# Moving one wait for constants on TensorE, and the order of the last attention steps on three engines

## The edit

Three things are moved. On PE, the wait for `in_const` goes from in front of the third query/key block to in front of the first `spread`. In PE's loop, `turn_o(g - CARRY)` goes from behind `values(g)` to in front of it, and now also runs in the last step, so that head 5 is turned in the loop. On ACT and DVE, `o_hi` and `o_lo` go from the front part of the step to just before `squares_of_o(g)` and `copy_o(g)`, and the roots and the scaling of head 5 come earlier in steps 29 and 30. No instruction is added or dropped.

```diff
--- before.py
+++ after.py
@@ -604,23 +604,23 @@
             for g in range(STEPS):
                 if g % NT == 3 and g // NT + 2 < H:
                     stage_bias(g // NT + 2)
-                if g > CARRY:
-                    o_hi(g - CARRY - 1)
                 if g + 2 < STEPS:
                     exps(g + 2, 0)
                 if g < CARRY and g % 2:
                     evict_qk(KC + 3 + g // 2, SSQ)
                 if g + 2 < STEPS:
                     exps(g + 2, 1)
+                if g == 29:
+                    root_of_o(5, 7)
                 if g <= CARRY + 2 and g % 2 == 0:
                     sa.split_hi(act, 0, KC + 3 + g // 2 + AHEAD)
                 if g + 1 < STEPS:
                     evict_turned(g + 1)
+                if g >= 27:
+                    o_hi(g - 27)
                 squares_of_o(g)
                 if g == 20:
                     root_of_o(0, 5)
-                if g == 29:
-                    root_of_o(5, 7)
             root_of_o(7, 8)
             for h in range(5, H):
                 o_hi(h)
@@ -944,6 +944,7 @@
             pe.wait_ge(ones_done, 1)
             for k in range(KC):
                 rms_sum(0, k)
+            pe.wait_ge(in_const, 16)
             pe.wait_ge(rstd_done, 1)
             spread(rstd, RB)
             for k in range(KC):
@@ -1021,7 +1022,6 @@
             for half in range(2):
                 qk_part(KC + 1, 1, half)
             pe.wait_ge(v_out, 2 * NT)
-            pe.wait_ge(in_const, 16)
             qk_part(KC + 2, SSQ, 0)
             scores(0)
             scores(1)
@@ -1034,15 +1034,14 @@
                     qk_part(KC + 3 + g // 2, SSQ, g % 2)
                 if g + 1 < STEPS:
                     turn(g + 1)
+                if g >= CARRY:
+                    turn_o(g - CARRY)
                 values(g)
-                if CARRY <= g < STEPS - 1:
-                    turn_o(g - CARRY)
 
             def last_heads(k):
                 if k == 4:
                     turn_o(H - 1)
 
-            turn_o(H - 3)
             turn_o(H - 2)
             pe.wait_ge(o_copied, STEPS - 1)
             two_products(6, 0, 4, lambda k: KC, sa, last_heads)
@@ -1589,8 +1588,6 @@
             for g in range(STEPS):
                 if g + 1 < STEPS:
                     combined(g + 1)
-                if g > CARRY:
-                    o_lo(g - CARRY - 1)
                 if g + 2 < STEPS:
                     biased(g + 2)
                 if g <= CARRY + 3 and g % 2:
@@ -1601,10 +1598,13 @@
                     roots_of_o(0, 5, 1)
                 if g in (22, 23, 24, 25, 26):
                     scale_o(g - 22)
-                copy_o(g)
                 if g == 30:
                     roots_of_o(5, 7, 2)
                     scale_o(5)
+                if g >= 27:
+                    o_lo(g - 27)
+                copy_o(g)
+                if g == 30:
                     scale_o(6)
             roots_of_o(7, 8, 3)
             scale_o(7)
```

## The computation

```python
sh1, sc1, g1, sh2, sc2, g2 = jnp.split(silu(c) @ ada_w + ada_b, 6)
h = rmsnorm(x, norm_mix) * (1 + sc1) + sh1
q, k, v = split(h @ w_in, 3)                    # 8 heads; q and k hold two halves of 64, v has 128
s1 = q1 @ k1.T / 8 - slope[head] * |pos_q - pos_k|
s2 = q2 @ k2.T / 8 - slope[head] * |pos_q - pos_k|
a = softmax(s1) - lam * softmax(s2)
o = rmsnorm(a @ v, subln) * 0.8
x = x + g1 * (o @ w_out)
```

## Baseline

| | |
|---|---|
| median of three runs | 2006.31 us (2004.75 to 2006.94) |
| the profiled execution | 2004.75 us |
| its span in the trace | 2003.0 us |
| PE busy | 1873.6 us, 94% |
| DVE busy | 1198.8 us, 60% |
| ACT busy | 904.9 us, 45% |
| share of PE in the chain that ended last | 83% |

### One profiled run, no edit

One profiled execution on the slowest core, in us unless ns is written; L12 is line 12 of the kernel. 1 busy time (PEld: TensorE's weight loads), 2 busy tenths in 40 slices (PEclk: granted clock), 3 DMA queues, 4 the chain that ended last, 5 costly groups with the idle time before them and its releaser, 6 DMA issues.

```text
span 2003.0 us, 26494 instructions
## 1 busy us (share of the span) xinstructions
PE 1873.6 (94%) x8578; PEld 1470.3 (73%) x8578; DVE 1198.8 (60%) x1842; ACT 904.9 (45%) x1373; POOL 200.9 (10%) x249
## 2 busy tenths in 40 slices
PE   7999897899999689899899999999997699999999
PEld 5777577788888477666678888887674578888887
DVE  6777774689888551433446666422699546666422
ACT  3566622387888442333334444312565434444311
POOL 0000001122222000211000000000476000000000
PEclk8999996799999798755889999999999789999999
DMA  9422132699999411100113232322121113232321
GB/s 397 159 95 95 53 127 117 233 367 379 375 375 365 175 55 68 36 0 0 42 54 105 93 105 88 112 94 84 43 73 53 43 54 106 93 105 90 111 94 63
DMA packets 72783, 259.11 MB, mean 129 GB/s; under 512 B 10256, under 2 KB 10384, under 8 KB 71440
## 3 DMA queue, kind: packets, MB, share of 16 engines
q1 hardware_dynamic: 67536, 247.78, 34.4%
q0 software_dynamic: 4608, 8.40, 1.1%
q10 hardware_dynamic: 576, 2.10, 0.3%
HBM read 254.04 MB, written 12.58 MB: 133 GB/s over the span
## 4 chain that ended last, share of the span: by engine, by line
PE 83%; DVE 7%; issue 5%; ACT 2%; DMA 1%; DVEq 0%; SPq 0%; POOL 0%; ACTq 0%; POOLq 0%
PE ps L918 18%; PE ps L919 17%; PE ps L920 17%; PE ps L1100 3%; PE ps L1102 3%; PE ps L1101 3%; PE ps L979 1%; DVE ps L2037 1%; PE ps L1120 1%; PE ps L1121 1%; PE ps L1122 1%; PE ps L1289 1%; PE ps L1307 1%; PE ps L1000 1%; PE ps L1156 1%
## 5 line engine op out<-in xcount | busy, mean ns | idle before, releaser
L918 PE MATMUL ps<-h_hi,w_hi 128*128 128x512 f32 x1248 | 500.0, 401 | 11.8 <-DVE h_lo L1470 7.8
L919 PE MATMUL ps<-h_lo,w_hi 128*128 128x512 f32 x1248 | 490.1, 393 | 0.0
L920 PE MATMUL ps<-h_hi,w_lo 128*128 128x512 f32 x1248 | 489.8, 392 | 0.0
L117 DVE TENSOR_TENSOR w_lo<-raw,w_hi 128x1024 fp32r<-128x1024 f32 x212 | 266.5, 1261 | 217.6 <-ACT w_hi L112 212.3
L112 ACT ACTIVATE w_hi<-raw 128x1024 fp32r<-128x1024 f32 x212 | 221.5, 1050 | 197.5 <-PE ps L920 162.5
L918 PEld LDWEIGHTS ps<-h_hi,w_hi 128*128 128x128 f32 x1248 | 237.0, 190 | 88.2 <-issue 40.0
L920 PEld LDWEIGHTS ps<-h_hi,w_lo 128*128 128x128 f32 x1248 | 236.6, 190 | 50.8
L919 PEld LDWEIGHTS ps<-h_lo,w_hi 128*128 128x128 f32 x1248 | 237.0, 190 | 49.3 <-issue 1.9
L1980 DVE SCALAR_TENSOR_TENSOR tmp<-ps,param,tmp 128x511 f32<-128x511 f32 (+1 forms) x176 | 131.9, 749 | 136.9 <-ACT tmp L814 124.9
L156 DVE TENSOR_TENSOR w_lo<-ring,w_hi 128x1024 fp32r<-128x1024 f32 x128 | 149.9, 1221 | 31.1 <-ACT w_hi L152 31.0
L814 ACT ACTIVATE tmp<-ps,param 128x512 f32<-128x512 f32 x88 | 68.8, 781 | 182.7 <-PE ps L920 182.7
(11 more groups left out here) (302 smaller groups left out, 2789.6 us busy)
## 6 DMA issues: line engine op xcount, KB each, us to landing
ring<-in_w_m SPq DMA_DIRECT2D x192, 512.0 KB, 5.5
raw<-in_w_b SPq DMA_DIRECT2D x180, 512.0 KB, 3.5
raw<-in_w_a SPq DMA_DIRECT2D x32, 512.0 KB, 3.8
ada_late<-in_ada_b SPq DMA_DIRECT2D x32, 512.0 KB, 4.5
ada<-in_ada_a SPq DMA_DIRECT2D x8, 1024.0 KB, 17.2
y_tok<-y_dram SPq DMA_DIRECT2D x8, 512.0 KB, 6.7
x<-in_x SPq DMA_DIRECT2D x2, 1024.0 KB, 5.7
h_dram<-h_tok ACTq DMA_DIRECT2D x4, 512.0 KB, 3.4
```

What stands on the lines that cost most here:

```text
L117: dve.tensor_tensor(self.lo[:, s, :], self.raw[:, s, :], self.hi[:, s, :].bitcast(F32), ALU.subtract).then_inc(self.lo_done, 1)
L918: pe.matmul(dst, hi, a_hi, start=first, stop=False, skip_group_check=True)
L919: pe.matmul(dst, hi, a_lo, start=False, stop=False, skip_group_check=True)
L920: return pe.matmul(dst, lo, a_hi, start=False, stop=last, skip_group_check=True)
```

## On the chip

Change in run time: +1.5%.

The changed kernel is slower: 2035.11 us (median of four runs, 2034.40 to 2039.02) against 2005.53 us for the kernel before in the same session; the ratio is 1.0154, 95% interval 1.0139 to 1.0169, about 31 us; the two medians are 29.6 us apart. The traced execution of the changed kernel took 2037.88 us, its span is 2036.1 us.

A forecast was written before the change was run, and what follows sets the result against it. PE, busy 94%, was taken as the bound, with gaps at the start and the end of attention. The late wait (+13.8) and the ring (+14) gave +27.8: 2032.6 us, 2034 as median; range 2022 to 2041 us.

The forecast's parts named there:

- The landing: Start of the kernel: the 809 KB of late constants land at 28.2 us, bounds 24.7 and 31.3.
- The spread: Start, on PE: the spread takes 1.6 us after the constants land; first V product at 33.2 us, +13.8.
- No catching up: From the first V product to 226 us: PE has no gap, so the start's +13.8 us delay stays.
- The ring: Attention steps 26 to 31: PE, VectorE and ScalarE wait on each other in rounds of 8.1 us; +9.3 at full clock.
- The closing chain: End of attention, last turn to output projection: about 6.3 us at full clock, some 2 us more at half clock.
- the third edit: End of attention: turn_o ahead of values, said to undo the 1.7 us that earlier biases give back in step 27.
- The gain of the biases: Steps 27 to 29: biases ahead of h_lo shorten each round by 1.7 us, 5 us in all, without the ring.
- The clock: End of attention: low clock adds 1.2 to 1.6 us in each of three rounds, raising +9.3 to +14 us.
- The signs: Expected trace: PE idle 12 to 28 us, clock 0.50, V at 33, turn_o waits 4 to 6, projection near 284 us.
- An early landing: Rival at the start: constants there by 14 us, only the end of attention costs, 2020 us; chance 4%.
- a ring that doesn't form: Rival at the end of attention: moves gain 1.7 us in each of three steps, -5 us, total 2015 us; chance 4%.
- The warm ring: Rival at the end of attention: rounds stay at full clock, +9.3 us, total 2029 us; chance 22%.

The follow-up runs named there:

- the second trace of before: The unchanged kernel traced once more: one run, 2006.93 us; its output projection starts at 254.36 us, against 256.21 in the first trace.
- the wait alone: Kernel before with only the wait for in_const moved in front of the first spread: ratio 1.0054 (1.0034 to 1.0074), median 2019.74 against 2005.90 us.
- that edit put back: Changed kernel with the in_const wait at its old place and TensorE's old order, ScalarE's and VectorE's orders new: 1.0039 against the kernel before, 8 us.
- the kernel with h_lo alone: Kernel before with only VectorE's o_lo call moved to just ahead of copy_o: ratio 0.9976, 5 us faster; measured again, 0.9979.
- the added matmuls: Changed kernel with the in_const wait at its old place, plus 24 unread matmuls ahead of turn_o in each of steps 27 to 29: 1.0065 against the kernel before.
- the end of attention alone: Changed kernel with the in_const wait back at its old place, only the last attention steps reordered: 1.0089 (1.0073 to 1.0104) against the kernel before, 18 us.

## Looking back

### Why the prediction was right, point by point

It said 2034 us, the median is 2035.11; the change is +27.8 forecast, 30 to 31 measured. Both terms and what makes them are in the traces. That the total came within about 1 us is in part luck: up to the projection the delay is 28.5 us against the one trace of before and 30.4 against the other.

- **The landing.** 28.2 us was interpolated between two neighbours; it is 27.8. The order of issue held. The Trainium skill (DMA: Bandwidth & Descriptors, Two DMAs through the same engine are not ordered) was weighed as a way to an earlier landing; both places of the transfer that were tried landed in their turn, at 27.8 and by 16.8 us. What it forbids, to count on that without a semaphore, isn't tested by this.
- **The spread.** 1.6 us was taken between 1.16 and twice that; it took 2.08 (27.86 to 29.94; VectorE starts at 29.98). The chain from rb_kept to V was 3.37 us, for 3.3 in the sum. Together +13.96 against +13.8. The long idle time is not what made the spread slow, or not alone: in the second trace of before it took 2.08 us too, at 14.11 us behind an idle stretch of 1.61, and V started at 19.73.
- **No catching up.** Shown by the wait alone: 13.3 or 13.8 us in step 26 against the two traces of before, 12.1 or 13.9 at the projection.
- **The ring.** Its members and its length hold: 9.2 us for a round worked out as 8.1 at full and some 9.4 at half clock, 10.4 with the split of a weight block, 11.1 with the table load. The trace follows the sum step by step: from one pair of exponentials to the next it is 9.45 and 10.40 us (246.90, 256.35, 266.75), from there to the last turn (276.42) 9.67, where the sum at full clock had 8.1, 9.05 and 8.15; each is 1.35 to 1.5 longer. That is the 1.2 to 1.6 given for the clock, and the rows of PE show where it lies: turn_o takes 1.11 us for 0.6, values 1.91 for 1.06. The closing chain took 8.3 us for 6.3 and 2 more at the low clock. That makes 15.5 us; the first of these exponentials came 0.9 us earlier than the sum had them, which leaves the 14.6 of the trace, for +14. Alone it is 15.7 to 17.5 us, 0.89%. The term was slightly small, since the low clock took its share in every round and +14 counted on some of it being spared.
- **Which edit undoes the gain.** Here a step missed. The prediction puts it on the third edit, turn_o ahead of values: "The third edit undoes it". With that edit put back, 0.39% remains. The late h_hi on ScalarE is much to blame too: h_lo waits for it, turn_o for h_lo, and the scores stand behind turn_o. At the projection, taking TensorE's order back saves 8.7 us (271.87 to 263.16), and taking back h_hi with the root and the scaling of head 5 another 11.7. Taken alone, TensorE's order costs 0.19%. The early biases gain only with the early h_hi, 0.21 to 0.24%. The total wasn't touched, as all edits were in the kernel.
- **The gain of the biases.** 1.7 us a step, 5 us in all, had been set for a kernel without the ring. The kernel with h_lo alone has it: 4 to 5 us.
- **The clock.** The forecast gave it 4.7 us of the +14 (14 less 9.3), 5.7 if all were cold. By the rounds above, what goes beyond the sum at full clock is 6.2 us, and the added matmuls gave back 4 to 5 of it. The Trainium skill (TensorE: Matmul & The Clock Gate, HAM oscillation) describes bursts that each start cold when the waits behind them are long; in the end of attention alone, turn_o and values are at half clock in every round from the first wait on (turn_o 1.11 us, against 0.60 to 0.66 in steps 27 to 30 with the added matmuls), and so this trace agrees. In the changed kernel some matmuls (the scores at 253.06, 1.19 us) were back at the full one within a round, so there not every matmul of a burst is cold.
- **The signs.** Idle time of PE before the spread, V at 33 us, waits of 4 to 6 us for h_lo, and the projection near 284 us came as written. Two did not. The recorded clock before the spread is 1.00 and not 0.50, though the spread ran slowly (last section), and in the ring it is 0.60 in the window of the first late turn_o and values and 0.84 over 250 to 260 us as a whole; only in the last round it is 0.50 (the two windows below). And behind the projection the first pair of traces differs by 4.6 us.

```profile
250.00:254.00 4.00, 3.69 (x16) 2.88 (x16) 0.95 (x4) 0.40 (x2) 0.00 (x0) 0.60 0.19 78
271.00:275.00 4.00, 2.82 (x12) 2.53 (x12) 1.08 (x2) 0.00 (x0) 0.00 (x0) 0.50 0.00 0
```

- **The rivals.** An early landing and a ring that doesn't form are out by the traces. The warm ring (2029 us) was the nearest. No run shows it as it would be, as the added matmuls also stood in the way: with them the projection is 11.5 or 13.4 us late, where the warm ring had +9.3.

### What to carry to other kernels

Here a wait cost the landing of what it names. Before one is moved forward, look up where that transfer stands in its queue, since the bytes issued ahead of it counted at both places tried; if the wait must stand early, the transfer has to go early too. When engines hand work round in a loop, an instruction moved "out of the way" on one engine has to be followed until it meets the same engine again: here moving one (h_lo) gained 5 us, and moving its supplier (h_hi) and its consumer (turn_o) too made the kernel 18 us slower than before.

### What the runs showed of the hardware

The record of the granted clock doesn't always say at what rate matmuls ran behind an idle stretch. Two windows of the changed kernel, with the spread and with the first V products, and three of these products:

```profile
28.00:30.00 2.00, 1.94 (x8) 1.64 (x8) 0.02 (x1) 0.00 (x0) 0.00 (x0) 1.00 0.99 418
34.00:36.00 2.00, 2.00 (x6) 1.57 (x5) 1.95 (x6) 0.00 (x0) 0.00 (x0) 1.00 1.02 430
...
34.34 0.63 PE L940 MATMUL ps<-w_lo,h_hi 128*128 128x512 f32 x1
34.77 0.63 PE L938 MATMUL ps<-w_hi,h_hi 128*128 128x512 f32 x1
35.20 0.63 PE L939 MATMUL ps<-w_hi,h_lo 128*128 128x512 f32 x1
```

The record says 1.00, yet the products follow each other every 0.43 us and the spread took 2.08 us, where it had taken 1.16. 512 columns in 0.43 us is the lower level, 1.2 GHz; from 38.2 us on the same products are 0.23 us apart. In the first trace of before the record had fallen to 0.50 within 3 us. The second trace of before also has 1.00 in every window from 12 to 26 us, with products 0.43 us apart up to 24.1, so it takes no long wait for the record to be off. The distance between equal matmuls is the safer reading.

And matmuls that add nothing to the result can pay: 72 of them took 4 to 5 us off a kernel with waits of 4 to 6 us (0.65% against 0.89%, intervals that just overlap, and 4.1 us in one trace of each). Where the waits are 1.5 us and less, 24 of them gained nothing.
